# A four-layer transformer kernel on one core: float32 turns on TensorE made float32r turns

## The chip, the cores and the metric

The kernel runs on one core of a Trainium2 chip. The metric is the device time of one execution in microseconds (us), less is better. TensorE is the matrix engine and writes to PSUM; its weight loads are listed apart (PEld). VectorE (DVE), ScalarE (ACT) and GpSimd (POOL) do the rest, and SyncE (SP) starts the transfers of the weights. float32r is the type in which TensorE takes 4-byte operands in its quick way.

## The reference

A sequence of 256 tokens of width 1024 passes two hybrid layers (retention, sparse attention with compressed keys and a selection, and a gated recurrence, joined by `w_out` and a layer norm) and then a second block of two layers (dilated attention, a feed-forward part, block attention, a feed-forward part), all in float32. Cut to its frame:

```python
def hybrid_layer(x, w_in, w_out, ...):
    proj = x @ w_in                                    # [256, 3352]
    y_ret = retention(rq, rk, rv) * silu(rg)
    y_nsa = nsa(...) * silu(ng)
    y_lru = rg_lru(...) * silu(lg)
    y = concatenate([y_ret, y_nsa, y_lru]) @ w_out
    return layer_norm(DEEPNORM_ALPHA * x + y, ln_g, ln_b)

for l in range(2): x = hybrid_layer(x, w_in[l], w_out[l], ...)
x = x + dilated_attention(rmsnorm(x)) @ a_w_o          # 24 heads, three dilations
x = x + relu(rmsnorm(x) @ ffn_w1[0])**2 @ ffn_w2[0]    # 1024 -> 4096 -> 1024
x = x + block_attention(rmsnorm(x)) @ b_w_o            # 16 heads
x = x + relu(rmsnorm(x) @ ffn_w1[1])**2 @ ffn_w2[1]
```

## The kernel before

Every engine has its program written out by hand, in a fixed order, with semaphores between them; no scheduler moves anything.

The weights come in chunks of 512 rows by up to 512 columns (`w_raw`, three places). ScalarE copies a chunk to float32r (`w_hi`, L1442), VectorE writes the rest `w_raw - w_hi` (`w_lo`, L1939) into a ring of four places. The activations are split alike (`act_hi`, `act_lo`, or `hid` and `early_acts` in the feed-forward parts). Each product is then three float32r matmuls, high by high, high by low, low by high: L775 to L777 with 512 columns of weights as the moving operand ("tok"), L806 to L808 with 256 tokens as the moving operand ("feat"). `gemms(name)` runs the blocks of one weight matrix; `in0`, `out0`, `in1`, `out1` belong to the hybrid layers, then `dsw`, `dswo`, `up0`, `down0`, `moba`, `mobao`, `up1`, `down1`.

A turn here is `pe.transpose(bank, src, ident)`: a 128x128 piece `src` is the stationary operand (loaded as weights), the identity `ident` is the moving one, and the result lands in PSUM, from where ScalarE or VectorE takes it. Both are float32. There are 456 of them: queries and keys, probabilities, rotated and gated tiles, the residual `x`. They stand in runs of 3 to 12 between the weight products, which go on while the softmax of a unit is under way on the other engines. The attention products (for instance L979 and L1009), the small ones at L1310 and L1311 and a few others are ordinary float32 matmuls.

`ident` is brought by GpSimd's queue and `ident_in` says that it is there. SBUF is laid out once: `area` overlaps `hid`, `early_acts` and a rest, and carries the attention's tiles (`proj`, `qkv`, `nsa_P`, `block_P` and others are cuts of it).

## Time and profile before

| what | us |
|---|---|
| median of 2 runs | 887.58 (887.51 and 887.64) |
| span of the profiled execution | 885.3 |
| median less the span | 2.3 |
| TensorE busy | 880.5 |
| TensorE weight loads busy | 756.8 |
| VectorE busy | 620.8 |
| ScalarE busy | 492.5 |

The span goes from the first to the last instruction; the page gives no other time of the profiled execution, so the 2.3 us are the difference to the median of the runs. The granted clock of TensorE is 1.00 over the whole span (the upper level, 2.4 GHz). Matmuls are pipelined, so one's record overlaps the next, and the distance between starts tells what one costs.

### The profile page before, as it was taken

How to read it: one execution, taken by the hardware profiler on the slowest of the kernel's cores; microseconds unless marked ns; L12 is line 12 of the kernel's file. 1: busy time of each engine (PE TensorE's matmuls, PEld its weight loads, DVE VectorE, ACT ScalarE, POOL GpSimd, SP SyncE). 2: the span in 40 equal slices, each digit the busy share in tenths (PEclk: the TensorE clock that was granted, in tenths of full speed). 3: DMA queues.
4: the chain of work that ended last, by engine and by line, in shares of the span. 5: the costliest groups of instructions: out<-in, count | busy, mean ns of one | idle time of the engine just before them, and what ended most of it. 6: DMA issues, size and time to landing. Idle time of an engine off the chain costs nothing.

```text
span 885.3 us, 13714 instructions
## 1 busy us (share of the span) xinstructions
PE 880.5 (99%) x5548; PEld 756.8 (85%) x5548; DVE 620.8 (70%) x1064; ACT 492.5 (56%) x741; POOL 40.8 (5%) x70
## 2 busy tenths in 40 slices
PE   9999999999999999999999999999999999999998
PEld 7987888987888888878999988888777899998886
DVE  5889987989988987776666644466778586664441
ACT  6656846566847654575555533345657565554330
POOL 2600010000000000100000000000000000000000
PEclk9999999999999999999999999999999999999999
DMA  8962355642344678623555566665553276556540
GB/s 299 329 246 96 96 191 148 239 142 96 120 154 155 238 246 228 173 68 110 187 189 186 188 199 199 194 194 186 167 167 120 95 258 200 185 188 193 173 159 24
DMA packets 79486, 155.55 MB, mean 176 GB/s; under 512 B 5672, under 2 KB 7880, under 8 KB 79424
## 3 DMA queue, kind: packets, MB, share of 16 engines
q1 hardware_dynamic: 75200, 142.81, 48.9%
q0 software_dynamic: 4224, 11.87, 4.8%
q8 instruction: 44, 0.72, 0.3%
q14 instruction: 18, 0.15, 0.0%
HBM read 153.56 MB, written 1.11 MB: 175 GB/s over the span
## 4 chain that ended last, share of the span: by engine, by line
PE 99%; ACT 0%; DMA 0%; DVE 0%; issue 0%
PE ps L775 19%; PE ps L777 19%; PE ps L776 19%; PE ps L806 9%; PE ps L807 8%; PE ps L808 8%; PE ps_mid L993 1%; PE ps_mid L979 1%; PE ps_mid L1009 1%; PE ps L1086 1%; PE ps_mid L1061 1%; PE ps_mid L775 1%; PE ps L1099 1%; PE ps_mid L777 1%; PE ps_mid L776 1%; PE ps_mid L1199 1%
## 5 line engine op out<-in xcount | busy, mean ns | idle before, releaser
L1939 DVE TENSOR_TENSOR w_lo<-w_raw,w_hi 128x2048 fp32r<-128x2048 f32 x133 | 299.7, 2260 | 140.8 <-ACT w_hi L1442 140.5
L1442 ACT ACTIVATE w_hi<-w_raw 128x2048 fp32r<-128x2048 f32 x133 | 251.0, 1891 | 190.9 <-PE ps L777 141.3
L775 PE MATMUL ps<-w_hi,act_hi 128*128 128x512 f32 (+1 forms) x446 | 178.2, 399 | 0.0
L777 PE MATMUL ps<-w_hi,act_lo 128*128 128x512 f32 (+1 forms) x446 | 171.2, 384 | 0.0
L776 PE MATMUL ps<-w_lo,act_hi 128*128 128x512 f32 (+1 forms) x446 | 170.8, 383 | 0.0
L775 PE MATMUL ps<-w_hi,hid 128*128 128x512 f32 x296 | 116.3, 393 | 0.0
L777 PE MATMUL ps<-w_hi,hid 128*128 128x512 f32 x296 | 115.3, 389 | 0.0
L776 PE MATMUL ps<-w_lo,hid 128*128 128x512 f32 x296 | 115.3, 389 | 0.0
L806 PE MATMUL ps<-act_hi,w_hi 128*128 128x256 f32 x384 | 110.0, 287 | 0.0
L808 PE MATMUL ps<-act_hi,w_lo 128*128 128x256 f32 x384 | 107.6, 280 | 0.0
L807 PE MATMUL ps<-act_lo,w_hi 128*128 128x256 f32 x384 | 107.6, 280 | 0.0
L775 PEld LDWEIGHTS ps<-w_hi,act_hi 128*128 128x128 f32 x446 | 83.8, 188 | 19.5 <-issue 3.3
L777 PEld LDWEIGHTS ps<-w_hi,act_lo 128*128 128x128 f32 x446 | 83.7, 188 | 16.9
L776 PEld LDWEIGHTS ps<-w_lo,act_hi 128*128 128x128 f32 x446 | 84.0, 188 | 13.7
L806 PEld LDWEIGHTS ps<-act_hi,w_hi 128*128 128x128 f32 x384 | 72.5, 189 | 1.2 <-issue 0.3
L807 PEld LDWEIGHTS ps<-act_lo,w_hi 128*128 128x128 f32 x384 | 72.5, 189 | 0.1
L808 PEld LDWEIGHTS ps<-act_hi,w_lo 128*128 128x128 f32 x384 | 72.4, 189 | 0.0
L806 PE MATMUL ps<-early_acts,w_hi 128*128 128x256 f32 x256 | 71.7, 280 | 0.0
L808 PE MATMUL ps<-early_acts,w_lo 128*128 128x256 f32 x256 | 71.5, 279 | 0.0
L807 PE MATMUL ps<-early_acts,w_hi 128*128 128x256 f32 x256 | 71.5, 279 | 0.0
L775 PEld LDWEIGHTS ps<-w_hi,hid 128*128 128x128 f32 x296 | 55.6, 188 | 11.9 <-issue 0.8
L777 PEld LDWEIGHTS ps<-w_hi,hid 128*128 128x128 f32 x296 | 55.6, 188 | 11.7
(380 smaller groups left out, 1222.3 us busy)
## 6 DMA issues: line engine op xcount, KB each, us to landing
w_raw<-in_ffn_w SPq DMA_DIRECT2D x64, 1024.0 KB, 5.3
w_raw<-in_w_in SPq DMA_DIRECT2D x21, 1024.0 KB, 5.8
w_raw<-in_a_w_qkv SPq DMA_DIRECT2D x18, 1024.0 KB, 5.0
w_raw<-in_b_w_qkv SPq DMA_DIRECT2D x12, 1024.0 KB, 5.1
w_raw<-in_w_out SPq DMA_DIRECT2D x8, 1024.0 KB, 5.0
w_raw<-in_b_w_o SPq DMA_DIRECT2D x4, 1024.0 KB, 5.1
w_raw<-in_w_in SPq DMA_DIRECT2D x12, 256.0 KB, 5.7
w_raw<-in_w_in SPq DMA_DIRECT2D x4, 512.0 KB, 3.6
```

The lines of the kernel that those rows point to most:

```text
L775: pe.matmul(o, ah, wh, start=first, stop=False)
L776: pe.matmul(o, ah, wl, start=False, stop=False)
L777: mm = pe.matmul(o, al, wh, start=False, stop=last)
L806: pe.matmul(o, wh, ah, start=k == 0 and f % 2 == 0, stop=False)
L807: pe.matmul(o, wh, al, start=False, stop=False)
L808: mm = pe.matmul(o, wl, ah, start=False, stop=k == 7 and f % 2 == 1)
L979: pe.matmul(nsa_scores(2 * p + e)[0], q[e][:, 128:256], k[e][:, :], start=True, stop=True)
L993: mm = pe.transpose(ps4[:, 128 * i:128 * i + 128], nsa_weights(u)[:, at:at + 128], ident[:, :])
L1009: pe.matmul(o[64 * e:64 * e + 64, :], v(0, e), nsa_turned(2 * p + e)[:, 0:S], start=p % 4 == 0, stop=False)
L1061: mm = pe.matmul(o.rearrange("p (t n) -> p t n", t=2), q(e, g, 1), k(e, g, slice(0, 2)), start=True, stop=True)
L1442: act.activation(w_hi[:, c % RING, :, 0:n], w_raw[:, c % RAW, :, 0:n], ACT.Copy).then_inc(w_hi_done, 1)
L1939: dve.tensor_tensor(lo, w_raw[:, c % RAW, :, 0:n], hi.bitcast(F), ALU.subtract).then_inc(w_lo_done, 1)
```

## The change

All 456 turns take float32r operands. The identity gets a float32r copy, `ident_r`, made by ScalarE (`ident_done` says that it is there, and TensorE's first turns wait for that in place of `ident_in`). The data are not converted: `x_turn`, `y_turn`, `tables_turn` and `turned_view` name the same bytes as `x`, `y`, `tables` and `area`, with the type float32r, and the PSUM bank is addressed as float32r too. The order of TensorE's instructions is otherwise the same.

Besides, the first 128x128 tile of `x` is turned both ways behind `up0`. VectorE forms the difference of the first 64 rows in `rep` and, ahead of `down1`, adds 1e25 times it to the residual.

The core of the diff (the other callers of `turn` are alike):

```diff
--- before.py
+++ after.py
@@ -265,14 +265,19 @@
-        x = sb("x_res", [128, TT, D])
-        y = sb("y_tok", [128, TT, D])
+        with nc.sbuf_tensor("x_res", [128, TT, D], F) as x:
+            pass
+        x_turn = sb("x_turn", [128, TT, D], FR)
+        with nc.sbuf_tensor("y_tok", [128, TT, D], F) as y:
+            pass
+        y_turn = sb("y_turn", [128, TT, D], FR)
...
         ident = sb("ident", [128, 128])
+        ident_r = sb("ident_r", [128, 128], FR)
...
+        def turned_view(at, n):
+
+            return hid_flat[:, at:at + n] if at + n <= 16384 else early_room[:, at - 16384:at - 16384 + n]
...
+            def turn(bank, at, src):
+
+                return pe.transpose(bank[:, at:at + 128].bitcast(FR), src, ident_r[:, :])
+
...
@@ -909,8 +946,7 @@
                 pe.wait_ge(ln_norm, TT * l + t + 1)
                 for k in range(KD):
-                    mm = pe.transpose(act_bank[2 * t + k // 4][:, 128 * (k % 4):128 * (k % 4) + 128],
-                                      x[:, t, 128 * k:128 * k + 128], ident[:, :])
+                    mm = turn(act_bank[2 * t + k // 4], 128 * (k % 4), x_turn[:, t, 128 * k:128 * k + 128])
                     if k % 4 == 3:
                         mm.then_inc(at_ps, 1)
...
@@ -1196,7 +1231,7 @@
                 if u:
                     emptied(u - 1)
                 for i, at in enumerate((S, 0, 128)):
-                    mm = pe.transpose(t_bank(3, u, 0)[:, 128 * i:128 * i + 128], block_P[:, u % 4, at:at + 128], ident[:, :])
+                    mm = turn(t_bank(3, u, 0), 128 * i, turned_view(BLOCK_P + 384 * (u % 4) + at, 128))
                 mm.then_inc(t_ready, 1)
...
@@ -1353,7 +1386,7 @@
                 f, o = FIRST[f"in{l}"], FIRST[f"out{l}"]
                 part(f + 2, 0)
                 if l == 0:
-                    pe.wait_ge(ident_in, 16)
+                    pe.wait_ge(ident_done, 1)
                 nsa_transposes(l, (0, 1), 2)
...
@@ -1420,6 +1453,8 @@
             gemms("up0", halfway=lambda: residual_acts("dswo", 1))
+            turn(ps6, 0, x_turn[:, 0, 0:128])
+            pe.transpose(ps7[:, 0:128], x[:, 0, 0:128], ident[:, :]).then_inc(both_turned, 1)
             gemms("down0", after={(7, 0): lambda: residual_acts("down0", 0)})
...
@@ -1753,6 +1788,9 @@
                 act.wait_ge(vec_out, 32)
+                if l == 0:
+                    act.wait_ge(ident_in, 16)
+                    act.activation(ident_r[:, :], ident[:, :], ACT.Copy).then_inc(ident_done, 1)
                 nsa_transposed(l, 0)
...
@@ -2712,6 +2750,9 @@
             gemms("up0", also={(0, 0): lambda: residual_rest(FFN0_U, 2, 1)})
+            dve.wait_ge(both_turned, 1)
+            done(dve.tensor_copy(rep[:, :], ps6[0:64, 0:128]))
+            done(dve.tensor_tensor(rep[:, :], rep[:, :], ps7[0:64, 0:128], ALU.subtract))
             gemms("down0", also={(7, 0): lambda: acts_lo(MOBA_U, KD, 1, (0, 1))})
...
@@ -2723,6 +2764,7 @@
+            done(dve.scalar_tensor_tensor(out=x[0:64, 0, 0:128], in0=rep[:, :], scalar=1.0e25, in1=x[0:64, 0, 0:128], op0=ALU.mult, op1=ALU.add))
             gemms("down1")
```

ScalarE at its first use of the identity, in block 2 of `in0`, before (`ps_mid` is a group of PSUM banks):

```order
28 L1442 ACTIVATE w_hi<-w_raw 128x2048 [waits acc_ready,w_arrived1]
29 L1745 ACTIVATE area<-ps_mid 128x512 [waits stg_ps,vec_out]
30 L1442 ACTIVATE w_hi<-w_raw 128x2048 [waits w_used,w_arrived2]
31 L1468 ACTIVATE area<-ps 128x256 [waits acc_ready]
```

and after:

```order
28 L1477 ACTIVATE w_hi<-w_raw 128x2048 [waits acc_ready,w_arrived1]
29 L1793 ACTIVATE ident_r<-ident 128x128 [waits ident_in,vec_out]
30 L1780 ACTIVATE area<-ps_mid 128x512 [waits stg_ps]
31 L1477 ACTIVATE w_hi<-w_raw 128x2048 [waits w_used,w_arrived2]
32 L1503 ACTIVATE area<-ps 128x256 [waits acc_ready]
```

One ACTIVATE is added, behind a split of `w_hi` and ahead of the first emptying of turned tiles (now L1780).

TensorE at its first turns, before:

```order
123 L777 MATMUL ps<-w_hi,act_lo 128x280
124 L1292 MATMUL ps_mid<-ident,area 128x128 [waits acc_free1,vec_sb,acc_free0,ident_in]
125 L1292 MATMUL ps_mid<-ident,area 128x128 x7
126 L775 MATMUL ps<-w_hi,act_hi 128x280 [waits w_lo_done]
```

and after:

```order
123 L815 MATMUL ps<-w_hi,act_lo 128x280
124 L761 MATMUL ps_mid<-ident_r,hid 128x128 [waits acc_free1,vec_sb,acc_free0,ident_done]
125 L761 MATMUL ps_mid<-ident_r,hid 128x128 x7
126 L813 MATMUL ps<-w_hi,act_hi 128x280 [waits w_lo_done]
```

The wait on `ident_in` has become one on `ident_done`; the 8 turns stand where they stood, and `hid` is the name that the same bytes of `area` now have.

VectorE at the end of `up0`, before:

```order
723 L2016 TENSOR_TENSOR y_tok<-y_tok 128x512 [waits acc_free1]
724 L1939 TENSOR_TENSOR w_lo<-w_raw,w_hi 128x2048 [waits w_hi_done]
725 L2036 TENSOR_TENSOR hid<-y_tok,hid 128x512 [waits hh_done]
726 L1939 TENSOR_TENSOR w_lo<-w_raw,w_hi 128x2048 [waits w_hi_done] x6
```

and after:

```order
723 L2054 TENSOR_TENSOR y_tok<-y_tok 128x512 [waits acc_free1]
724 L1977 TENSOR_TENSOR w_lo<-w_raw,w_hi 128x2048 [waits w_hi_done]
725 L2074 TENSOR_TENSOR hid<-y_tok,hid 128x512 [waits hh_done]
726 L2754 COPY rep<-ps_mid 64x128 [waits both_turned]
727 L2755 TENSOR_TENSOR rep<-rep,ps 64x128 [waits dve_step]
728 L1977 TENSOR_TENSOR w_lo<-w_raw,w_hi 128x2048 [waits w_hi_done,dve_step]
729 L1977 TENSOR_TENSOR w_lo<-w_raw,w_hi 128x2048 [waits w_hi_done] x5
```

Two operations and the wait on `both_turned` now stand between the last `hid` and the six splits.

## Rows read from the trace of the kernel before

**Rows 1.** The page: span, busy time by engine, and the chain that ended last.
```profile
span 885.3 us, 13714 instructions
PE 880.5 (99%) x5548; PEld 756.8 (85%) x5548; DVE 620.8 (70%) x1064; ACT 492.5 (56%) x741; POOL 40.8 (5%) x70
...
PE 99%; ACT 0%; DMA 0%; DVE 0%; issue 0%
PE ps L775 19%; PE ps L777 19%; PE ps L776 19%; PE ps L806 9%; PE ps L807 8%; PE ps L808 8%; PE ps_mid L993 1%; PE ps_mid L979 1%; PE ps_mid L1009 1%; PE ps L1086 1%; PE ps_mid L1061 1%; PE ps_mid L775 1%; PE ps L1099 1%; PE ps_mid L777 1%; PE ps_mid L776 1%; PE ps_mid L1199 1%
```

**Rows 2.** Groups of instructions by line and form: busy us, mean ns, idle before.
```profile
L1199 PE MATMUL ps_mid<-ident,area 128*128 128x128 f32 x48 | 7.8, 272 | 0.0
...
L1086 PE MATMUL ps<-ident,area 128*128 128x128 f32 x48 | 7.2, 282 | 0.3 <-ACT area L1670 0.3
```

**Rows 3.** Timeline, TensorE, block attention: start us, us, engine, line, names.
```profile
634.52 0.49 PE L1199 MATMUL ps_mid<-ident,area 128*128 128x128 f32 x3
634.85 0.60 PE L1025 MATMUL ps_mid<-ident,area 128*128 128x128 f32 x4
635.20 0.47 PE L775 MATMUL ps<-w_hi,act_hi 128*128 128x512 f32 x1
635.51 0.39 PE L776 MATMUL ps<-w_lo,act_hi 128*128 128x512 f32 x1
635.74 0.40 PE L777 MATMUL ps<-w_hi,act_lo 128*128 128x512 f32 x1
```

**Rows 4.** Groups of weight loads (PEld) by line and form.
```profile
L806 PEld LDWEIGHTS ps<-act_hi,w_hi 128*128 128x128 f32 x384 | 72.5, 189 | 1.2 <-issue 0.3
...
L1199 PEld LDWEIGHTS ps_mid<-ident,area 128*128 128x128 f32 x48 | 6.1, 140 | 2.2 <-issue 0.2
...
L1305 PEld LDWEIGHTS ps<-area 128*32 128x32 f32 x128 | 1.9, 110 | 0.2
```

**Rows 5.** Timeline, TensorE, `up0`, first and last of 54 records in a row.
```profile
486.80 0.28 PE L807 MATMUL ps<-act_lo,w_hi 128*128 128x256 f32 x1
...
492.98 0.28 PE L806 MATMUL ps<-early_acts,w_hi 128*128 128x256 f32 x1
```

**Rows 6.** Timeline, TensorE, first layer.
```profile
53.30 0.41 PE L1310 MATMUL ps<-eyes,area 64*128 64x32 f32 x2
53.54 0.41 PE L1311 MATMUL ps<-area,rep 64*128 64x64 f32 x2
53.88 0.50 PE L775 MATMUL ps<-w_hi,act_hi 128*128 128x512 f32 x1
```

**Rows 7.** Timeline, ScalarE and TensorE, at the first turns; one group of ScalarE.
```profile
30.73 1.92 ACT L1442 ACTIVATE w_hi<-w_raw 128x2048 fp32r<-128x2048 f32 x1 [0.37 <-DMA w_raw<-in_w_in]
...
32.05 1.04 PE L1292 MATMUL ps_mid<-ident,area 128*128 128x128 f32 x8
...
L1602 ACT ACTIVATE area<-area,ttr_min 128x128 f32<-128x128 f32 x32 | 12.5, 390 | 0.0
```

**Rows 8.** Timeline at `out0`; window: us, busy PE, PEld, DVE, ACT.
```profile
116.48 4.49 DVE L1939 TENSOR_TENSOR w_lo<-w_raw,w_hi 128x2048 fp32r<-128x2048 f32 x2
...
118.92 0.46 PE L775 MATMUL ps<-w_hi,hid 128*128 128x512 f32 x1
...
45.00:119.00 74.00, 74.00 (x577) 61.22 (x576) 66.81 (x176) 51.05 (x110) 3.91 (x5) 1.00 0.42 146
```

**Rows 9.** VectorE's waits from 45 to 119 us: us, times, longest.
```profile
DVE area L2522 <- PE ps L1316: 1.8, 1, 1.8
...
DVE area L2541 <- PE ps_mid L930: 1.2, 1, 1.2
```

**Rows 10.** Timeline, VectorE, end of `up0`; group of its 64x128 copies.
```profile
507.27 0.69 DVE L2036 TENSOR_TENSOR hid<-y_tok,hid 128x512 fp32r<-128x512 f32 x1
510.10 2.29 DVE L1939 TENSOR_TENSOR w_lo<-w_raw,w_hi 128x2048 fp32r<-128x2048 f32 x1 [2.14 <-ACT w_hi L1442]
...
L2462 DVE COPY area<-ps 64x128 f32<-64x128 f32 x2 | 0.6, 283 | 0.2
```

More of the change, by code:

```diff
@@ L285, in build @@
         sb("area_rest", [128, AREA - 16384 - 2056])
-        tables = sb("tables", [128, 2304])
+        with nc.sbuf_tensor("tables", [128, 2304], F) as tables:
+            pass
+        tables_turn = sb("tables_turn", [128, 2304], FR)
         eyes = sb("eyes", [64, 32])
@@ L316, in build @@
         R += 1024
[L317 removed]
+        nsa_P, NSA_P = cut(R, 768, "p (s n) -> p s n", s=2), R
         R += 768
@@ L373, in build @@
         ident_in = sem("ident_in")
+        ident_done = sem("ident_done")
+        both_turned = sem("both_turned")
         x_in = [sem(f"x_in{i}") for i in range(KD // 2)]
@@ L474, in folded @@
             step = (512, 512, 128)[at]
-            return [qkv[:, :, c0 + step * j:c0 + step * j + 128] for j in range(2)], spread_columns(c0, step)
+            return [c0 + step * j for j in range(2)], spread_columns(c0, step)
         def spread_columns(c0, step):
@@ L483, in nsa_weights, with nsa_weights_turn, dil_weights_turn @@
             return nsa_P[:, u % 4, :] if u % 4 < 2 else y[:, u % 4 - 2, 256:640]
+        def nsa_weights_turn(u, at):
+            if u % 4 < 2:
+                return turned_view(NSA_P + 384 * (u % 4) + at, 128)
+            return y_turn[:, u % 4 - 2, 256 + at:384 + at]
+        def dil_weights_turn(u, at):
+            s = u % 6
+            return turned_view(DIL_P + 1152 * s + at, 128) if s < 4 else tables_turn[:, 1152 * (s - 4) + at:1152 * (s - 4) + at + 128]
         def nsa_turned(u):
@@ L902, in residual_acts @@
                         for k in (0, 1):
[L903 to L904 removed]
+                            mm = turn(act_bank[i], 128 * (2 * k + t), x_turn[:, t, 128 * (2 * i + k):128 * (2 * i + k) + 128])
                         if t == TT - 1:
@@ L920, in retained_acts @@
                     k, t = q // 2, q % 2
-                    mm = pe.transpose(ps7[:, 128 * q:128 * q + 128], y[:, t, 128 * k:128 * k + 128], ident[:, :])
+                    mm = turn(ps7, 128 * q, y_turn[:, t, 128 * k:128 * k + 128])
                 mm.then_inc(at_ps, 1)
@@ L929, in retention_transposes @@
                         p, t = q // 2, q % 2
-                        mm = pe.transpose((ps7, ps5)[c][:, 128 * q:128 * q + 128],
-                                          rot[:, t, 256 * c + 128 * p:256 * c + 128 * p + 128], ident[:, :])
+                        mm = turn((ps7, ps5)[c], 128 * q, turned_view(ROT + 512 * t + 256 * c + 128 * p, 128))
                     mm.then_inc(stg_ps, 1)
@@ L962, in retention_output_turned @@
                     for p in range(RET_HEADS // 2):
-                        mm = pe.transpose(ps7[:, S * t + 128 * p:S * t + 128 * p + 128], ret_oT[:, S * p + 128 * t:S * p + 128 * t + 128], ident[:, :])
+                        mm = turn(ps7, S * t + 128 * p, turned_view(CW + S * p + 128 * t, 128))
                 mm.then_inc(ro_ps, 1)
@@ L992, in nsa_weight_transposes @@
                 for i, at in enumerate((S, 0, 128)):
-                    mm = pe.transpose(ps4[:, 128 * i:128 * i + 128], nsa_weights(u)[:, at:at + 128], ident[:, :])
+                    mm = turn(ps4, 128 * i, nsa_weights_turn(u, at))
                 mm.then_inc(t_ready, 1)
@@ L1024, in stage_pair @@
                     for t in range(2):
-                        mm = pe.transpose(bank[:, 128 * t:128 * t + 128], qkv[:, t, 1024 * c + 128 * p:1024 * c + 128 * p + 128], ident[:, :])
+                        mm = turn(bank, 128 * t, qkv_turn(t, 1024 * c + 128 * p))
                     mm.then_inc(stg_ps, 1)
@@ L1045, in fold @@
                     for t in range(2):
-                        mm = pe.transpose(bank[:, S * j + 128 * t:S * j + 128 * t + 128], src[:, t, :], ident[:, :])
+                        mm = turn(bank, S * j + 128 * t, qkv_turn(t, src))
                 mm.then_inc(fold_ps, 1)
@@ L1085, in dil_transposes @@
                 for i, at in enumerate((768 + 128 * g, S * g, S * g + 128)):
-                    mm = pe.transpose(t_bank(2, u, g)[:, 128 * i:128 * i + 128], dil_weights(u)[:, at:at + 128], ident[:, :])
+                    mm = turn(t_bank(2, u, g), 128 * i, dil_weights_turn(u, at))
                 mm.then_inc(t_ready, 1)
@@ L1321, in compressed_scores_turned @@
                 for t in range(TT):
-                    mm = pe.transpose(ps7[:, 128 * t:128 * t + 128], cmp_L[:, 128 * t:128 * t + 128], ident[:, :])
+                    mm = turn(ps7, 128 * t, turned_view(BLK + 768 + 128 * t, 128))
                 mm.then_inc(cmp_s, 1)
@@ L1327, in compressed_transposes @@
                 for t in range(TT):
-                    mm = pe.transpose(ps7[:, 128 * t:128 * t + 128], cmp_L[:, 128 * t:128 * t + 128], ident[:, :])
+                    mm = turn(ps7, 128 * t, turned_view(BLK + 768 + 128 * t, 128))
                 mm.then_inc(cmp_t, 1)
```

23 lines of the change are left out of this document (12 added, 11 removed).

## Prediction

> **What bounds the kernel now.** I read the page's busy times and its chain first: TensorE is busy 880.5 of 885.3 us and the chain that ended last is 99% TensorE, nearly all of it weight products at L775 to L777 and L806 to L808 [rows 1]. So a nanosecond saved on TensorE is worth one, as long as VectorE and ScalarE deliver in time. Busy time of a pipelined matmul overlaps its neighbour's, so I take the cost of an instruction from the distance between starts, its pitch, in the timeline.
>
> The square turns (128x128, `pe.transpose`) are 456 in the trace: 13 lines, of which L1199 and L1086 stand as examples, each record 272 ns or a little more and hardly an idle moment ahead [rows 2]. Three of them at 634.52 last 0.49 us together, so (0.49 - 0.272) / 2 = 0.109 us lies between starts. The check is the whole stretch: from the first turn at 634.52 to the second product behind them at 635.51 is 0.99 us, for seven turns and one product of 0.23 (635.51 to 635.74), so 0.76 / 7 = 0.109 [rows 3]. 456 x 0.109 = 49.7 us, 5.6% of the kernel, is what is at stake.
>
> **What a turn costs now and why.** The distance 0.109 us for 128 columns of the moving identity is 0.85 ns a column. Products with float32r operands go from start to start in 0.23 us at 512 columns [rows 3] and in (492.98 - 486.80) / 53 = 0.117 at 256 [rows 5]: 0.11 us for 256 more columns, 0.43 ns each, and about 0.007 us fixed. A float32 turn streams at half that rate. The weight load of a turn is no obstacle: it takes 140 ns against 188 for a 128-column load of a float32r product, and 110 for one of 32 columns [rows 4]. (188 - 110) / 96 = 0.8 ns a column over a fixed 84, so 104 ns of a product's load is real occupation, and only 56 of a turn's.
>
> **The change part by part.**
>
> *456 turns, float32 to float32r.* Their order, waits and neighbours stay. If the identity then streams like any float32r operand, a turn's pitch is 0.117 - 128 x 0.43 ns = 0.062 us, a gain of 0.047. Ends: 0.055 (half of today's, with today's fixed part), and 0.109 with no gain. I take 0.062, since the rows at 256 columns are the nearest float32r streams.
>
> The last turn of a run gains nothing where a 128-column weight load follows: the 104 ns of that load lie behind the last turn's stream today, which is as long, and will stick out of one of 53. The turns stand in 96 runs, of 3 to 12; behind 8 of them stands L1099, whose load has 64 columns. That leaves (456 - 88) x 0.047 = 17.3 us; without the effect it would be 21.4, and at 0.055 a turn 24.6.
>
> The Trainium skill ("TensorE: Matmul & The Clock Gate", Terms) states that transpose mode is four times faster for FP32. The row shows half of that at most: an ordinary float32 instruction leaves two passes, and a 128-column pass at today's rate is 0.109, so a turn of one pass is twice as fast, not four times. By the page's figure a turn would already cost 0.055 and the sum would be nothing; the trace speaks for 0.109 [rows 3].
>
> *The identity's copy, `ident_r`.* TensorE's first turns wait for `ident_done` in place of the DMA. ScalarE makes the copy behind the split of w_hi, which runs from 30.73 to 32.65; the turns started at 32.05 [rows 7]. A 128x128 ACTIVATE takes 0.39 us with its exponential [rows 7]; with one the copy ends at 33.0, so TensorE stands 0.9 us (0.7 to 1.1) that it did not before. Nothing else is between: TensorE has no other work ahead of the turns, and behind it queue the products of the same block, whose weights were ready. Cost 0.9 us.
>
> *The tile turned both ways.* TensorE: 0.062 + 0.109 = 0.2 us at the end of `up0`, on the path. VectorE: a copy of 64x128 from PSUM, 283 ns by the nearest row, a subtraction alike and two waits of its own, put ahead of the split that it starts at 510.10 after 2.14 us idle [rows 10]. `both_turned` comes at about 502.6, before the VectorE instruction that stands ahead of that wait ends (507.96), so nothing waits. The same holds for the last addition, ahead of `down1`. Cost 0 there; if the cover were gone, under 1 us.
>
> *Who is late next.* With TensorE faster, the place with the least slack is the first `out0` chunk: VectorE ends its split at about 118.75 and TensorE uses it at 118.92, already in a longer record of 0.46 [rows 8]. Before it VectorE is busy 66.8 of 74 us [rows 8]. Of its idle time 3.0 us wait for TensorE itself and shrink with it [rows 9]; the rest is its own pace. TensorE would reach 118.9 some 80 x 0.047 - 0.9 = 2.9 us sooner, and I let 1 us of that be lost to VectorE (0 to 2.7). The second layer repeats it (VectorE's pair of splits stands at the same distance): 1 us more. In `dilated` a run of turns already waited for ScalarE's emptying of a bank, 0.3 us at L1086 [rows 2]; shorter turns hand some of their gain to that wait: 0.3. Elsewhere (the feed-forward blocks, block attention) the splits lie 10 us ahead and cost nothing.
>
> **Sum.** -17.3 + 0.9 + 0.2 + 2.0 + 0.3 = -13.9 us. From the profiled span that is 885.3 - 13.9 = 871.4, and with the 2.3 us between the span and the median of the two runs (887.58) the prediction is 873.7 us, 1.6% less. Own range: at 0.055 a turn, no loss behind the last and none to VectorE, -24.6 + 1.1 gives 864; with 0.065, 5.4 us lost to VectorE and 1 in `dilated`, 368 x 0.044 = 16.2 less 7.5 gives 879.
>
> **Rivals.**
>
> *A turn moves 32 bits either way (C).* The data must come out whole, not in float32r's rounded form. If the array needs two steps a column for that, whatever the operands are called, the pitch stays 0.109 and only the additions are left: 887.6 + 1.1 = 888.7. For it: the single pass with a short load [rows 4] is a path of its own and not that of ordinary float32. Against: float32 streams at 0.85 ns a column in every use, so the rate may belong to the type of the moving operand. The Trainium skill ("TensorEngine Tiling (Array Packing)", Restrictions and Gotchas) names one transpose mode for FP32 and FP32R inputs together; by that the two could as well be one path, and no row here shows a float32r turn.
>
> *The load becomes the bound (L).* If a float32r turn loads its data as a float32r product does, 188 ns, 104 of them occupied, the shorter stream hides nothing. Rows with a 128-column load and a short stream: two records of L1310 (32 columns) from 53.30 to 53.54, 0.12 each, and two of L1311 to the next product, 0.17 each, the change to float32r products included [rows 6]. At 0.12: 456 x 0.011 = 5 us more, 893.7; from no change (0.109) to 0.15 it is 888.7 to 907. For it: the 188 of every float32r load. Against: the short load seems to come with the turn, not with float32.
>
> *Short float32r streams are run as ordinary float32 (S), the case on the other side.* No float32r product here is narrower than 256 columns. If the engine treats 128 columns by the slow way, a turn becomes two passes, as an ordinary float32 instruction does (one L1310 and one L1311 in the program leave two records each [rows 6]): 2 x 0.109, +49.7 us, 938. It decides from a pitch of 0.146 on: (17.75 - 1.1) / 456 = 0.037 above today's. For it only that no narrow product exists here; against it, that the rate of float32r between 256 and 512 columns is a straight line with almost no fixed part.
>
> *The gain is larger (part of the forecast's case).* Over 17.75 us less, so below 869.8, needs a pitch near 0.055 or no loss behind the last turns, and VectorE in time.
>
> **How the numbers follow.** Forecast's case 0.56 (of it 0.16 below 869.8, 0.40 above), C 0.21, L 0.14 (0.01 of it above 905.3), S 0.08, anything else 0.01. A change of 2%, 17.75 us, is about what a measurement can tell from none here: faster 0.16, the same 0.75, slower 0.09. The predicted time is the likeliest case's, 874. The range takes in its own 864 to 879, C, and L up to 894; S, the far part of L and a small rest are left out.
>
> **What the profile after would show.** Three turns at a row lasting about 0.40 us in place of 0.49, the next product's record starting later behind the last turn than now; a turn's load record still 140 ns (188 says L); the first turns at about 33.0 in place of 32.05 with TensorE idle ahead; TensorE idle 1 to 3 us at the first products of `out0` and `out1`; 0.2 us at the end of `up0`. Turns at 0.49 for three say C, at over 0.7 S. What would make it wrong besides: VectorE and ScalarE so tight in the first 345 us that the gain there is gone, or a fixed cost where float32r and float32 instructions follow each other.

## The result and the profile after

The changed kernel takes 882.2 us (median of two runs, 882.14 to 882.26) against 887.58: 5.4 us or 0.6% less, ratio 0.994 with a 95% interval of 0.9921 to 0.9959. Five more runs (`after_again`), with 14 of the kernel before beside them (887.94), gave 882.21 (881.76 to 882.84), ratio 0.9935 (0.9923 to 0.9948), so the gain is real and small. Forecast were 874 us, a gain of 13.6. The sign holds, and so does the wide range with the rivals in it (864 to 894); the forecast's own case does not (864 to 879): less than half of the gain came.

The page of the changed kernel, span, busy time by engine and the chain that ended last, against [rows 1]:

```profile
span 880.5 us, 13724 instructions
...
PE 873.8 (99%) x5550; PEld 750.8 (85%) x5550; DVE 621.0 (71%) x1067; ACT 491.9 (56%) x742; POOL 40.8 (5%) x70
...
PE 87%; DVE 4%; ACT 4%; DMA 2%; issue 2%; SPq 0%; ACTq 0%; DVEq 0%
```

The span fell by 4.8 us, and TensorE is still busy 99% of it. The chain, 99% TensorE before, now leaves it for VectorE and ScalarE with 4% each: at a few places another engine was the last to be ready. These shares are not the loss. The chain follows the other engine's work back for a while even where TensorE stood for it only 0.2 us; TensorE's waits are listed below.

The groups of the turns by form (all go through the helper at L761 now), and the group of their loads, against [rows 2, 4]:

```profile
L761 PE MATMUL ps_mid<-ident_r,hid 128*128 128x128 f32 x170 | 19.0, 241 | 0.7 <-ACT ident_r L1793 0.7
...
L761 PEld LDWEIGHTS ps_mid<-ident_r,hid 128*128 128x128 f32 x170 | 18.1, 141 | 4.9 <-ACT ident_r L1793 0.9 <-issue 0.4
...
L761 PE MATMUL ps_mid<-ident_r,y_turn 128*128 128x128 f32 x48 | 6.0, 233 | 0.0
```

A turn's record is 241 and 233 ns in these groups (up to 255 in the others) instead of 272 to 282, so the turn did change, and its load's record is 141 ns, where it was 140: it did not become the 188 of a product. What that load costs stands in neither number. It comes out of the distance between starts. The same stretch of block attention as in [rows 3], TensorE's timeline:

```profile
630.22 0.72 PE L761 MATMUL ps_mid<-ident_r,hid 128*128 128x128 f32 x7
630.77 0.46 PE L813 MATMUL ps<-w_hi,act_hi 128*128 128x512 f32 x1
631.07 0.39 PE L814 MATMUL ps<-w_lo,act_hi 128*128 128x512 f32 x1
```

From the first turn to the second product behind the seven there were 0.99 us before and there are 631.07 - 630.22 = 0.85 now. That is 0.14 for six turns, 0.023 each, where the forecast had 0.047. Over the 96 runs of turns in the trace (of 2 to 12 turns; four have 2) the picture is the same. The first two distances between starts are mostly 57 to 68 ns, the further ones mostly 82 to 90 (median 85), and the first product behind the last turn starts mostly 0.083 to 0.089 after it, where it was 0.028. In the median a run of three takes 0.208 to that product instead of 0.245, one of eight 0.634 instead of 0.790. With the next product (0.302 behind, 0.314 before) a run of n gains about (n-1) x 0.024.

TensorE's waits in the changed kernel (what it waited for, us in total, times, longest):

```profile
PE ps L1445 <- DVE st L2732: 1.1, 1, 1.1
PE ps L761 <- ACT area L1705: 0.7, 2, 0.3
PE ps_mid L761 <- ACT ident_r L1793: 0.7, 1, 0.7
PE ps L813 <- DVE w_lo L1977: 0.4, 2, 0.2
PE ps_mid L1248 <- DVE area L2277: 0.3, 1, 0.3
PE ps L844 <- ACT gate_c L1504: 0.2, 1, 0.2
```

The first of these was there before (1.1 us, at the start). The second was 0.3 in one stand at L1086 [rows 2] and is 0.7 in two. The third is the copy of the identity; the last three are new.

To see where the time went I paired the matmul records of the two traces in their order (about 5548 pairs) and took the lead of the changed kernel at a given time of the old one, both counted from the first matmul. A lead is the time by which a kernel starts the same matmul earlier; a negative one is a lag. In the same table stand the experiments told of below; columns are us of the old kernel's time, entries us of lead:

```
                       24     34     46     56    120    304    496    512    712    792    880
after               -0.27  -0.99  -0.76  -0.60   0.26   1.58   4.05   3.84   5.68   4.83   4.82
after_again          0.12  -0.91  -0.65  -0.51   0.32   1.59   4.04   3.85   5.65   4.91   4.88
turn_only           -0.33  -1.33  -1.10  -1.12  -0.25   0.95   3.41   3.23   5.00   4.99   4.97
one_ident           -0.22  -0.14  -0.23  -1.28  -0.42   0.81   3.25   3.06   4.89   4.16   4.15
no_tile             -0.49  -1.05  -0.80  -1.76  -0.91   0.42   2.86   2.86   4.72   4.65   4.65
no_tile_one_ident   -0.45  -0.36  -0.17  -1.41  -0.58   0.73   3.18   3.17   5.03   5.03   5.03
early_copy          -0.73  -0.64  -0.44  -0.28   0.58   1.66   4.10   4.10   5.96   5.67   5.66
hybrid_only         -0.49  -0.31  -0.08  -1.89  -1.02   0.17   0.17   0.17   0.17   0.03   0.03
rest_only           -0.38  -0.37  -0.37  -1.81  -1.77  -1.53   0.94   0.94   2.77   2.77   2.77
```

Row one reads: 0.3 us behind before any turn is made, 0.7 more around the wait for `ident_r`, 2.6 regained in the two hybrid layers, 4.3 won behind them (less 0.2 at the tile turned both ways, between 496 and 512), 0.85 lost almost evenly in `up1`. The first 0.3 belong to the execution and not to the kernel: in `after_again` it is a lead of 0.1.

Each row is one execution. For most kernels it is one near the median of its runs, but not for all: that of `hybrid_only` took 887.08 us with a median of 886.08, that of `one_ident` 882.94 (the longest of five) with 881.75, that of `no_tile_one_ident` 882.04 with 881.26, that of `no_tile` 882.44 with 881.95. A loss that stands in one of these rows need not be the kernel's.

### The profile page after: what moved, and what is told of

Its sections match the earlier page's. It is cut to its first block, busy times and chain, and to the rows that moved or that the text cites. A ratio compares the mean times of both kernels' runs of the same rounds, so it can differ in the third digit from the quotient of the medians.

```text
span 880.5 us, 13724 instructions
## 1 busy us (share of the span) xinstructions
PE 873.8 (99%) x5550; PEld 750.8 (85%) x5550; DVE 621.0 (71%) x1067; ACT 491.9 (56%) x742; POOL 40.8 (5%) x70
## 4 chain that ended last, share of the span: by engine, by line
PE 87%; DVE 4%; ACT 4%; DMA 2%; issue 2%; SPq 0%; ACTq 0%; DVEq 0%
PE ps L813 17%; PE ps L815 16%; PE ps L814 16%; PE ps L844 9%; PE ps L845 9%; PE ps L846 9%; PE ps_mid L761 2%; DVE w_lo L1977 2%; ACT w_hi L1477 1%; DMA w_raw<-in_w_in 1%; PE ps_mid L1014 1%; PE ps L761 1%; PE ps_mid L1044 1%; PE ps_mid L813 1%; ACT y_tok L1609 1%
## 5 line engine op out<-in xcount | busy, mean ns | idle before, releaser
L844 PE MATMUL ps<-act_hi,w_hi 128*128 128x256 f32 x384 | 110.2, 287 | 0.2 <-ACT gate_c L1504 0.2
L844 PEld LDWEIGHTS ps<-act_hi,w_hi 128*128 128x128 f32 x384 | 72.4, 188 | 1.4 <-issue 0.6
L844 PE MATMUL ps<-early_acts,w_hi 128*128 128x256 f32 x256 | 71.9, 281 | 0.0
```

Source lines behind the costliest of these rows:

```text
L844: pe.matmul(o, wh, ah, start=k == 0 and f % 2 == 0, stop=False)
```

## Experiments

**What a turn costs by itself (`bench`).** The changed kernel with added TensorE instructions behind the last stage; the sources are slices of w_hi, the targets slices of two banks:

```diff
             gemms("down1")
+            for i in range(24):
+                pe.transpose(place(i), src(i).bitcast(F), ident[:, :])
+            for i in range(24):
+                pe.transpose(place(i).bitcast(FR), src(i), ident_r[:, :])
+            for i in range(24):
+                pe.transpose(place(i)[:, 0:64].bitcast(FR), src(i)[0:64, :], ident_r[0:64, 0:64])
...
+            for i in range(12):
+                pe.transpose(place(0).bitcast(FR), src(i), ident_r[:, :])
+                pe.matmul(ps7[:, :], src(i), w_hi[:, i % 4, 0, :], start=True, stop=True)
```

> The changed kernel with eight rows of extra TensorE work behind its last product (so its end is later; the output is the same), in this order: 24 float32 turns; 24 float32r turns; 24 float32r turns of a 64x128 piece (64 rows, load of 128 columns, identity of 64 columns); 24 float32r turns of a 128x64 piece (load of 64 columns, identity of 128); 24 float32r matmuls, load 128 columns, 128 moving; the same with 64 moving; 12 times a float32r turn and a 512-column product; 12 times a float32 turn and a 512-column product. Pitches by theory. Load theory (the load of a float32r turn holds its path for 85 ns, the stream takes 58): 0.109, 0.085, 0.085, 0.058 to 0.062, and 0.107 to 0.12 for both plain matmuls. Rival A (the array or the write of a turned tile takes 0.085 whatever is loaded): 0.085 for the 128x64 piece too, and about 0.045 for the 64x128 piece. Rival B (two instructions cannot be issued in less than 85 ns): 0.085 for all four kinds of float32r turn and not more for the plain matmul with 64 moving columns. Pairs of turn and product: with the product's 107 ns load sticking out behind the turn, 0.36 for float32r and 0.34 for float32; if a float32r turn alone gained its whole 50 ns, 0.29.

Measured: 902.8 us. The float32 turns stand 109 ns apart, the float32r turns 85 to 89, and the 64x128 piece, with the full load of 128 columns and half the stream, 84.5 as well. The stream is not what a float32r turn waits for, nor is the writing of its result, which is half as wide there. The pairs of a turn and a product, TensorE's timeline:

```profile
895.80 0.22 PE L1478 MATMUL ps_mid<-ident_r,w_hi 128*128 128x128 f32 x1
895.86 0.44 PE L1479 MATMUL ps<-w_hi 128*128 128x512 f32 x1
896.14 0.22 PE L1478 MATMUL ps_mid<-ident_r,w_hi 128*128 128x128 f32 x1
```

The turn takes 0.06 and the product behind it 0.284: 0.344 together over the pairs behind the first (the load theory had 0.36), where a product alone takes 0.227 (the products of `bench2`). With float32 turns the pair takes 0.344 too (0.027 + 0.317). A turn alone between products gains nothing, as the forecast's "last turn of a run" had it. The 128x64 pieces decided nothing, since the granted clock fell to half just there (below).

**The load's columns (`bench2`).** To hold the clock, each group of 16 now stands between 12 or 16 products of 512 columns (`products(k)` makes k of them):

```diff
             gemms("down1")
+            products(12)
+            for i in range(16):
+                pe.transpose(place(i)[0:64, :].bitcast(FR), src(i)[:, 0:64], ident_r[:, :])
+            products(16)
+            for i in range(16):
+                pe.transpose(place(i)[0:96, :].bitcast(FR), src(i)[:, 0:96], ident_r[:, :])
...
+            for i in range(16):
+                pe.matmul(place(i)[0:64, :], src(i)[:, 0:64], act_hi[:, i % 8, 0:128], start=True, stop=True)
+            products(16)
+            for i in range(120):
+                pe.transpose(place(i).bitcast(FR), src(i), ident_r[:, :])
```

> The changed kernel with rows of its own behind the last stage, each group of 16 between 16 products of 512 columns (so that the clock stays at 1.0): float32r turns of a piece of 128 rows by 64 columns (load of 64 columns, stream of 128 rows), of 128 by 96, of 128 by 128, of 64 by 64, then plain float32r products with a load of 128 and of 64 columns and 128 moving rows, then 120 turns with nothing between. The outputs keep their form; only time is added. Load theory: the pitch of a turn follows the columns of the loaded piece, with the stream of 128 rows at 2.4 GHz (0.053 us) as its floor: 0.055 to 0.060 / 0.062 to 0.072 / 0.085 / 0.055 or less. Issue theory (a fixed pace of the queue for each turn, whatever is loaded): 0.085 for all four. Stream or write theory: the first three all 0.085, and only the 64 by 64 piece shorter; the 64 by 128 piece of the first bench, 0.0845, speaks against it. Plain products: 0.11 with 128 columns loaded, 0.055 to 0.07 with 64 by the load theory. The 120 turns: 0.085 at first, then, if the halving seen in the first bench belongs to turns alone, 0.106 or more with a granted clock of about 0.5 from some 5 us on.

TensorE's timeline, of each group the first record and its last (of the first group one and the tenth behind it); in the names stand the loaded piece, as rows\*columns, and the moving operand:

```profile
880.28 0.22 PE L1471 MATMUL ps<-ident_r,w_hi 128*64 128x128 f32 x1
880.89 0.22 PE L1471 MATMUL ps<-ident_r,w_hi 128*64 128x128 f32 x1
...
884.65 0.22 PE L1474 MATMUL ps_mid<-ident_r,w_hi 128*96 128x128 f32 x1
885.67 0.23 PE L1474 MATMUL ps<-ident_r,w_hi 128*96 128x128 f32 x1
...
889.50 0.22 PE L1477 MATMUL ps_mid<-ident_r,w_hi 128*128 128x128 f32 x1
890.74 0.25 PE L1477 MATMUL ps<-ident_r,w_hi 128*128 128x128 f32 x1
...
899.39 0.22 PE L1483 MATMUL ps_mid<-act_hi,w_hi 128*128 128x128 f32 x1
901.01 0.28 PE L1483 MATMUL ps<-act_hi,w_hi 128*128 128x128 f32 x1
...
904.86 0.22 PE L1486 MATMUL ps_mid<-act_hi,w_hi 128*64 128x128 f32 x1
905.76 0.22 PE L1486 MATMUL ps<-act_hi,w_hi 128*64 128x128 f32 x1
...
909.55 0.22 PE L1489 MATMUL ps_mid<-ident_r,w_hi 128*128 128x128 f32 x1
919.77 0.25 PE L1489 MATMUL ps<-ident_r,w_hi 128*128 128x128 f32 x1
```

First three groups, same stream of 128 rows: 0.61/10 = 0.061 us for 64 loaded columns, 1.02/15 = 0.068 for 96, 1.24/15 = 0.083 for 128 (0.086 once the first two distances, 0.058 and 0.067, are past; 10.22/119 = 0.086 over the 120). A fixed pace of the queue would have given 0.085 for all. So the pace follows the load, down to the stream's own 0.06. A turn with fewer loaded columns also writes fewer rows of PSUM, but that is not what counts: the first three turns of the third group have all 128 of both and start 0.058 and 0.067 apart. Their loads start at 889.27, 889.50 and 889.58 and the next at 889.67 and 889.76, so from the second on the loads keep 0.086, and the turns go faster only until they have caught up with them. The 0.062 of the forecast is what a turn's stream takes, and it is seen only where the load is short or has a lead. Plain products with 128 moving rows: 1.62/15 = 0.108 for 128 loaded columns (0.111 settled), 0.060 for 64. The 64x64 piece took 0.055.

The loads' records of the same groups:

```profile
L1489 PEld LDWEIGHTS ps<-ident_r,w_hi 128*128 128x128 f32 x60 | 8.5, 142 | 0.1
...
L1483 PEld LDWEIGHTS ps<-act_hi,w_hi 128*128 128x128 f32 x8 | 1.5, 192 | 0.0
...
L1474 PEld LDWEIGHTS ps<-ident_r,w_hi 128*96 128x96 f32 x8 | 1.0, 126 | 0.1
...
L1471 PEld LDWEIGHTS ps<-ident_r,w_hi 128*64 128x64 f32 x8 | 0.9, 111 | 0.1
```

192 ns of record go with a pace of 111 for the product, 142 with 86 for the turn. If the pace is what a load occupies, 81 ns of the record lie outside it in one, 56 in the other. The forecast had taken the 84 of the product's loads off the turn's too.

The Trainium skill ("TensorE: Matmul & The Clock Gate", Back-to-back issue gap) states about 81 ns as the sustained spacing of pairs of load and matmul at 128 moving columns; the turns' 85 are near it, the plain float32r products' 111 are not. The same page of the Trainium skill, in its section on LDWEIGHTS, puts a load in ns at its columns over 1.2, whatever the rows, which makes an estimate of 107 ns for 128 columns: the plain products' 111 are near it, the turns' 85 are shorter, and the 64-row piece's 84.5 agrees that rows do not matter.

**Runs of three, and the clock (`bench3`).** Behind the last stage:

```diff
             gemms("down1")
...
+            for i in range(96):
+                pe.transpose(place(i), src(i).bitcast(F), ident[:, :])
+            products(32)
+            for i in range(96):
+                pe.transpose(place(i)[:, 0:64].bitcast(FR), src(i)[0:64, :], ident_r[0:64, 0:64])
+            products(32)
+            for i in range(96):
+                pe.transpose(place(i).bitcast(FR), src(i), ident_r[:, :])
+                if i % 3 == 2:
+                    pe.matmul(ps7[:, :], src(i), w_hi[:, i % 4, 0, :], start=True, stop=True)
```

> The changed kernel with rows of its own behind the last stage: 96 float32 turns alone, 32 products of 512 columns, 96 float32r turns of a 64 by 128 piece, 32 products, then 32 times three float32r turns and a product. The outputs keep their form; only time is added. First question: what took the clock to half in the first bench, where 24 float32 turns, 24 float32r turns and 24 of 64 rows stood in a row, and not in the second, where 120 float32r turns ran for 10.3 us at clock 1.0. If float32 turns do: the clock falls within the first 96 (10.5 us). If the pieces of 64 rows do: within the second 96. Second question: the cost of runs of three. By the load theory each three take 0.058 + 0.067 + 0.085 or so and the product behind them 0.30: a period of 0.51 us, against 0.109 x 3 + 0.227 = 0.554 with float32 turns; by the step on record (0.047 for each turn but the last) it would be 0.46.

TensorE's timeline, one period, and the last product of the 32:

```profile
916.97 0.46 PE L1479 MATMUL ps<-w_hi 128*128 128x512 f32 x1
917.27 0.22 PE L1477 MATMUL ps<-ident_r,w_hi 128*128 128x128 f32 x1
917.33 0.23 PE L1477 MATMUL ps_mid<-ident_r,w_hi 128*128 128x128 f32 x1
917.39 0.25 PE L1477 MATMUL ps<-ident_r,w_hi 128*128 128x128 f32 x1
917.48 0.46 PE L1479 MATMUL ps<-w_hi 128*128 128x512 f32 x1
...
932.89 0.46 PE L1479 MATMUL ps<-w_hi 128*128 128x512 f32 x1
```

The period is (932.89 - 916.97) / 31 = 0.514 us. With float32 turns it would be 2 x 0.109 + 0.344 (the pair measured above) = 0.562: 0.048 for three turns, twice 0.024. The load theory said 0.51, the forecast's step 0.46.

**The turns in one half of the program.** In both, `turn` makes a float32 turn unless `quick[0]` is set, the flag changes at `gemms("dsw", 6)`, both identities come by their own transfer, and the tile turned both ways is left out. The edit of `hybrid_only` (in `rest_only` the two values are exchanged):

```diff
+            quick = [True]
+
             def turn(bank, at, src):
+                if not quick[0]:
+                    return pe.transpose(bank[:, at:at + 128], src.bitcast(F), ident[:, :])
                 return pe.transpose(bank[:, at:at + 128].bitcast(FR), src, ident_r[:, :])
...
+            quick[0] = False
             gemms("dsw", 6)
```

> float32r turns in the two hybrid layers alone (208 of the 456 turns, in 48 runs); the other 248 are float32 turns again, as in the kernel before. Both ident tiles come by a transfer of their own and no tile is turned both ways. Load theory (a float32r turn inside a run goes at the pace of its own 128-column load, 0.085 us instead of 0.109, and the last turn of a run gains nothing): (208-48) x 0.024 = 3.8 us raw, of which 1.5 to 2.5 are lost again where TensorE comes sooner to VectorE's and ScalarE's work, so 885.0 to 886.1 against 887.6. Prediction on record (0.047 for each turn but the last of a run): 160 x 0.047 = 7.5, less the same, 881.5 to 882.5. If the two parts of the program do not add up, something other than the turns themselves carries the gain.

> The counterpart: float32 turns in the two hybrid layers, float32r turns in everything behind them (248 turns in 48 runs). Load theory: (248-48) x 0.024 = 4.8 us raw, and TensorE there hardly waits for another engine, so nearly all of it stays: 0.3 to 0.6 lost, 4.2 to 4.5 gained, 883.1 to 883.4 against 887.6, more than twice what the hybrid part brings. Prediction on record: 200 x 0.047 = 9.4, so 878.2 to 878.8. A rival to the loss at other engines, that the gain of a turn differs between the stages, would show as another pitch inside the runs of the one half than of the other.

Measured, beside 887.94 for the kernel before: `hybrid_only` 886.08 us (885.07 to 888.16), ratio 0.998 (0.9971 to 0.9989); `rest_only` 884.22 (883.49 to 884.47), ratio 0.9955 (0.9941 to 0.9969). The gains are 1.9 and 3.7 us, 5.6 together, and `after_again`, run beside them, gains 5.7: by the medians the halves add up. The first lies within the 1.5 to 2.5 or so that the load theory gave it, the second is 0.5 short of its 4.2; the forecast's step of 0.047 had 5 to 6 and 9. The table shows a loss that has nothing to do with the turns: both profiled executions lose 1.4 to 1.8 us between 46 and 56 us, `rest_only` too, in which no turn up to there is changed. That of `hybrid_only` is 1 us longer than the median of its runs, so how much of this loss its other runs have is not known. Behind that, from 56 us on, the halves add up in the traces as well: `hybrid_only` gains 2.1 up to 304 (after: 2.2), `rest_only` 4.3 from 304 to 712 (after: 4.1, and the 0.2 of the tile). Of the 3.8 us raw in the hybrid layers and 4.8 behind them, 2.6 (from 34 us on, in the changed kernel) and 4.3 stay.

**The additions, one by one.** Leaving out the tile turned both ways (no TensorE turns, no VectorE operations, nothing added to the residual):

```diff
-            turn(ps6, 0, x_turn[:, 0, 0:128])
-            pe.transpose(ps7[:, 0:128], x[:, 0, 0:128], ident[:, :]).then_inc(both_turned, 1)
...
```

> The changed kernel without the tile turned both ways (no extra turns, copy, difference or addition of 1e25 times it). Theory: 0.2 us less than the changed kernel, 882.0. Rival: the addition ahead of the last down block also disturbs VectorE and the weights of up1, where the changed kernel lost 0.85 us of its lead between 712 and 792 us; then 1.1 us less, 881.1.

A transfer for each identity in place of ScalarE's copy:

```diff
+                pool.dma_start(ident_r[:, :], dram["c_ident"]).then_inc(ident_in, 16)
                 pool.dma_start(ident[:, :], dram["c_ident"]).then_inc(ident_in, 16)
...
-                    act.wait_ge(ident_in, 16)
-                    act.activation(ident_r[:, :], ident[:, :], ACT.Copy).then_inc(ident_done, 1)
```

> The changed kernel with the float32r identity brought by a second transfer in GpSimd's queue in place of ScalarE's copy; the first turns wait for the two transfers. Theory: the stand of 0.75 us at the first turns goes, 881.4. Rival: the transfers behind it in that queue come 0.5 us later each and something waits for them, or VectorE sets the pace of the first layer, so nothing is gained: 882.2.

Both, with `ident_r` as the only identity:

> Both of these together, with the float32r identity alone (its transfer takes the place of the float32 one). Theory: 0.75 + 0.2 us less than the changed kernel, 881.2, and the lead over the kernel before is 6.4 us. If the loss in up1 comes from the added operations as well: 880.4.

Measured, beside 887.61 for the kernel before on that chip: 881.95 us (881.48 to 884.86, ratio 0.9936, 0.9924 to 0.9948), 881.75 (880.96 to 882.94, ratio 0.9931, 0.9919 to 0.9943) and 881.26 (880.27 to 883.48, ratio 0.9925, 0.9913 to 0.9937). The intervals overlap: these times do not tell the three from the changed kernel or from each other. The medians themselves stand where the theories put them within 0.4 us (882.0, 881.4, 881.2). The traces tell more, by stretch: without the tile the step of 0.2 us between 496 and 512 is gone, so it cost 0.2 as forecast; with the transfer the step between 24 and 34 us, 0.7, is gone. But what that gives is taken away again before 56 us in the profiled executions, which are 0.5 to 1.2 us longer than the medians of these three. TensorE's waits, and the first ones of all engines from 36 to 52 us, of `rest_only`, which shows it most plainly:

```profile
PE ps L1343 <- issue: 0.8, 1, 0.8
...
ACT w_hi L1481 <- DMA w_raw<-in_w_in: 5.4, 1, 5.4
ACT y_tok L1640 <- DVE ttr_min L2250: 2.5, 1, 2.5
DVE w_lo L1978 <- ACT w_hi L1481: 1.9, 1, 1.9
```

A weight transfer comes up to 5.4 us after ScalarE is ready for it (2.9 in the changed kernel, 3.3 in its repetition, 3.5 in the kernel before), and VectorE's split behind it is late. TensorE stands at L1343 (L1305 before), for which the profile names no releaser. In the kernel's text it waits there for `cmp_blk`, which comes behind VectorE's L2491; that ends at 52.03 and TensorE starts at 52.14, so VectorE it was, as far as the trace shows. All four kernels with an identity transfer in place of the copy show it, but so does `no_tile`, which has none. One execution of each was profiled, four of these five in an execution 0.5 to 1.2 us longer than the median of the kernel's runs, so it may as well be a matter of the execution. What sets the pace of the transfers in the first 50 us was not separated.

**The copy kept, but earlier (`early_copy`).** No tile, and ScalarE's copy set where it waits for a weight transfer anyway:

```diff
             def lru_exponentials():
...
+                act.wait_ge(ident_in, 16)
+                act.activation(ident_r[:, :], ident[:, :], ACT.Copy).then_inc(ident_done, 1)
...
```

> The changed kernel without the tile turned both ways, and with ScalarE's copy into ident_r set a few instructions earlier, behind the exponentials at 27.2 us, where ScalarE waits for a weight transfer anyway. In the changed kernel TensorE stood 0.75 us for that copy before its first turn. If that stand is worth its whole length at the end: 0.75 less than no_tile's 881.95, so 881.2. If the pace of the first 50 us is set by the weight transfers and VectorE (as the two kernels with a transfer in place of the copy suggest, where the 0.75 us was lost again by 50 us): 881.9, no gain. In the trace the lead over the kernel before at 32 us tells whether the stand is gone (0 to -0.4 us instead of -1.0), and the lead at 56 us whether it stays gone.

Measured, beside 887.41 for the kernel before: 881.45 us (880.74 to 881.88), ratio 0.9929 (0.9915 to 0.9943), span 879.6, the shortest of the profiled executions. The time lies between the two expectations. ScalarE's timeline:

```profile
27.95 0.21 ACT L1783 ACTIVATE lam_exp<-lam_exp 128x4 f32<-128x4 f32 x1
28.04 0.31 ACT L1785 ACTIVATE ident_r<-ident 128x128 fp32r<-128x128 f32 x1
```

The lead does not fall between 24 and 34 us (-0.73, -0.64), is at -0.28 by 56 and 5.66 at the end, 0.8 above the changed kernel's, with the tile's 0.2 in it and 0.6 that the changed kernel lost more behind 712 us. Counted from 24 us on it has won 4.83 by 496 us and the changed kernel 4.32: of the 0.8 us won between 24 and 34, 0.5 stays. By the times alone it is 0.5 below `no_tile`, inside the spread.

**The loss in `up1`.** VectorE only waits for `both_turned`, takes no difference and adds none to the residual; TensorE still turns the tile both ways:

```diff
             dve.wait_ge(both_turned, 1)
-            done(dve.tensor_copy(rep[:, :], ps6[0:64, 0:128]))
-            done(dve.tensor_tensor(rep[:, :], rep[:, :], ps7[0:64, 0:128], ALU.subtract))
...
-            done(dve.scalar_tensor_tensor(out=x[0:64, 0, 0:128], in0=rep[:, :], scalar=1.0e25, in1=x[0:64, 0, 0:128], op0=ALU.mult, op1=ALU.add))
```

> The changed kernel in which the tile is still turned both ways on TensorE, but VectorE only waits for it: it takes no difference and adds nothing to the residual. It asks whose the evenly spread loss of 0.8 us in up1 is, which three profiles with the tile show and four without it do not. If it comes of TensorE's two added turns (their place in the row of instructions), it is there again: mean pitch of up1's products 117.8 ns and not 116.7. If it comes of VectorE's three operations or of the residual with the difference in it, it is gone, 116.7, and the end is 0.8 us earlier than the changed kernel's. If the pitch takes either value by chance of the execution, it tells nothing; the first bench, which has the tile and 116.7, points that way.

> The changed kernel once more, unaltered, beside the two that float the float32r turns in one half of the program. If the 882.2 us measured first are its time, it comes out at 881.9 to 882.6. In its first trace the gain by aligned instructions fell from 5.68 us at 712 us of the old kernel's time to 4.83 at 792, in up1; if that loss is the kernel's own it comes again (0.8 to 0.9 us, evenly), if it was one execution's chance the lead stays at 5.6 or so and that profile's span is 879.7 instead of 880.5.

Measured: `turn_only` 882.11 us (881.41 to 882.85), ratio 0.9939 (0.9927 to 0.9952); `after_again` as given at the top. In `up1` (from 716 to 783 us) the mean distance of two products is 117.8 ns in the changed kernel, in its repetition and in `one_ident`, 116.9 in `hybrid_only`, and 116.7 in the kernel before and the other eight. That the repetition has it again speaks against a chance of one execution. With VectorE's three operations gone and TensorE's turns kept, it is gone too. But the three kernels with added instructions at their end have those operations and 116.7. So the operations alone do not explain it. The expected 0.8 us does not show in the times either: 882.11 is 0.1 below the changed kernel's 882.2, and the profiled execution of `turn_only` is already 0.3 us further behind at 34 us and 0.5 at 56. What decides is open; in the traces it is worth 0.8 us.

## Why the prediction was wrong, point by point

The forecast's sum beside what the runs gave, in us:

```
                                     forecast   measured
turns                                  -17.3      -8.6    360 x 0.024
identity's copy                         +0.9      +0.8    a lag of 0.3 to 1.1 at the first turn
tile turned both ways                   +0.2      +0.2
VectorE late in the hybrid layers       +2.0      +1.2    3.8 - 2.6, not all VectorE
behind them                             +0.3      +0.5    4.8 - 4.3
not foreseen: start, up1                 -        +1.1    0.27 + 0.85
sum                                    -13.9      -4.8
```

The right column closes by construction: the turns are the number of them times the gain of one, and the rows for the hybrid layers and behind them are what is left of the stretches' gain. The 3.8 count all 160 turns of the hybrid layers that gain, the 2.6 (2.65) are counted from the first turn on, -1.07, to 1.58. The 0.27 at the start are that execution's.

**The step that failed** is the sentence "(188 - 110) / 96 = 0.8 ns a column over a fixed 84, so 104 ns of a product's load is real occupation, and only 56 of a turn's", and with it "The weight load of a turn is no obstacle". The 84 ns were read off loads of products (one of them an ordinary float32 product of 32 columns) and taken off a turn's load, which is of another kind. The turn's load occupies 85 ns of its 141, by the distance of starts where nothing else holds it up, more than the 62 of the float32r stream and less than the 109 of the float32 one. So the bound moved from the stream to the load half-way, and a turn gained 0.024 instead of 0.047. The sentence on a pitch of 0.062 went wrong with it: its ends, 0.055 and 0.109, had 0.085 between them, but the forecast's own case went only up to 0.065. This is 8.7 us of the 9.1 between forecast and measured sum. No row of the kernel before could show it: there every turn was bound by its stream. A record's length is not an occupation, and the forecast needed a bound from above, 0.109 down to 0.06 with nothing known between, rather than a value near its lower end.

**The stream's 0.062** was right: 0.057 to 0.061 where the load was short or had a lead.

**"The last turn of a run gains nothing"** was right: pairs of 0.344 and 0.344, a run of three 0.048. So was its exception: ahead of L1099 (now L1134), whose load has 64 columns, five of the six runs of six turns gain 0.158 to 0.175 in the paired records, where (n-1) x 0.024 is 0.120.

**The rivals.** *C*, that a turn moves 32 bits either way, is out: with 64 columns loaded a float32r turn takes 0.061. *S* is out by the same row. *L* had the mechanism, the load as the bound, but with the product's load of 188 ns and as a loss; the load stayed at 141 and the bound still cost half the gain. Between "no obstacle" and L lay what happened, and it had no case of its own.

**The copy** came out as forecast, the first turns at 33.13 where 33.0 was said, although the copy itself took 0.29 and not 0.39: ScalarE's split ahead of it was 0.2 later than before. TensorE's and ScalarE's timelines of the changed kernel, against [rows 7]:

```profile
33.13 0.87 PE L761 MATMUL ps_mid<-ident_r,hid 128*128 128x128 f32 x8 [0.66 <-ACT ident_r L1793]
...
32.78 0.29 ACT L1793 ACTIVATE ident_r<-ident 128x128 fp32r<-128x128 f32 x1
```

**VectorE late at the first products of `out0` and `out1`** was wrong as to place: nothing stands there. Half the gain per turn also asked less of VectorE, so whether 1 us would have been lost there at the forecast's pace was not tried. What was lost came in small steps: 0.3 in each layer across the two lines of retention scores (L979, L980) behind a run of three turns, for which the profile names no wait, but where the records of the two lines start in another order than before; about 0.3 in each at the product behind eight turns of `x_turn`, two thirds of it a wait for the split, as here:

```profile
144.12 0.79 PE L761 MATMUL ps_mid<-ident_r,x_turn 128*128 128x128 f32 x8
145.11 0.49 PE L813 MATMUL ps<-w_hi,act_hi 128*128 128x512 f32 x1 [0.20 <-DVE w_lo L1977]
```

and 0.3 once at L844 behind `gate_c`. Behind the hybrid layers 0.23 went at the turns of `dilated` that wait for a bank, and 0.23 at L1248. The steps are read from the paired records alone and were not tried by themselves.

## What to carry to other kernels

A turn or a short product has two prices, its stream and its load, and an edit that halves the one hands the bound to the other: before pricing it, find rows where the other is the bound, or keep the whole range between them open. The length of a load's record says which kind of load it is, not how long it holds up the next; only the distance of starts does. Since the last turn of a run pays for the next product's load of 128 columns, longer runs gain more than many short ones, and a single turn between products gains nothing from faster operands.

## What the runs showed of the hardware besides

A load of 128 float32r columns for a turn keeps a pace of 85 ns and one for a plain product 111; the type of the operands is the same.

TensorE's granted clock fell to half in a stretch of nothing but turns of 64-row pieces. Two kinds of rows of `bench3`: windows (us, busy PE, PEld, DVE, ACT, POOL, granted clock, DMA share, GB/s), and TensorE's timeline there:

```profile
898.00:900.00 2.00, 2.00 (x27) 2.00 (x26) 0.00 (x0) 0.00 (x0) 0.00 (x0) 1.00 0.00 0
...
902.00:904.00 2.00, 2.00 (x18) 2.00 (x17) 0.00 (x0) 0.00 (x0) 0.00 (x0) 0.50 0.00 0
...
912.00:914.00 2.00, 2.00 (x10) 1.68 (x9) 0.00 (x0) 0.00 (x0) 0.00 (x0) 1.00 0.00 0
```

```profile
897.37 0.25 PE L1474 MATMUL ps_mid<-ident_r,w_hi 64*128 64x64 f32 x1
...
900.89 0.31 PE L1474 MATMUL ps_mid<-ident_r,w_hi 64*128 64x64 f32 x1
901.01 0.31 PE L1474 MATMUL ps<-ident_r,w_hi 64*128 64x64 f32 x1
```

The 96 float32 turns of 128 rows ahead of this ran from 879.5 to 889.9 at clock 1.00 (2.4 GHz), and the 120 float32r turns of 128 rows of `bench2` for 10.2 us likewise. The pieces of 64 rows (L1474) began at 897.37; at 900.9 their distance went from 0.083 to 0.127 us, at a granted clock of 0.50 (1.2 GHz). Behind them products of 128 rows ran at 0.427 each until the clock rose at 911.1, and at 0.227 after. In `bench` it fell at 884.1, just behind 24 such pieces (881.8 to 883.8). The 16 pieces of 64x64 in `bench2`, 0.9 us long, changed nothing. Whether it is the pieces' rows or their short stream was not tried apart. In this kernel no stretch is made of such pieces, and its clock is 1.0 throughout.
